# Query and key projections with half-head tiles, rotated between two tiles and placed by SBUF transfers

## What was changed

The exchanged weight tiles are dropped: 18 tiles of the mixer's input projection in place of 23. One query tile now holds the first halves of four heads, the next the second halves of the same four, so that there are two pairs for eight heads; VectorE forms the products between the two tiles and leaves both rotated halves in a staging tile, from which eight transfers on the SP queue bring them to the tile that attention reads. The key is one tile that holds both halves; its rotation multiplies across the partitions, and four transfers place it. There is one staging tile for all of these. A score matmul now waits for the transfers and no longer for VectorE's add.

```diff
+PAIRED = ((0, 1, 4, 5), (2, 3, 6, 7))
...
+        self.rst = view(r2, 16384 + 8 * TG, (2, SW), BF16)
...
+    def wait_roped(self, g, si):
+
+        S = self.S
+        for i in range(si + 1):
+            self.wait_ge(S.qmv[0, i], g.i)
+            self.wait_ge(S.qmv[1, i], g.i)
+            self.wait_ge(S.kmv[i], g.i)
...
-        self.wait_ge(S.rope, qkey)
+        self.wait_roped(g, qkey)
...
-    def rope_cos(self, g, j, s, u, r0):
+    def rope_a(self, g, t, s, u, r0):
+
         M, S, n = self.M, self.S, s.n
         self.wait_rel(r0)
         self.wait_ge(S.cos, g.i)
-        self.wait_ge(S.prj, (g.i, "a", j, s.idx))
+        self.wait_ge(S.prj, (g.i, "a", t, s.idx))
         self.e.tensor_tensor(out=M.rp[:, r0.i, 0:n], in0=M.bank[u.i][:, 0:n], in1=M.cosT[:, s.c0:s.c1], op=ALU.mult).then_inc(
-            S.rpm.h, S.rpm.tick((g.i, j, s.idx, 0)))
-
-    def rope_sin(self, g, j, s, u, r0, r1):
+            S.rpm.h, S.rpm.tick((g.i, t, s.idx, 0)))
+
+    def rope_b(self, g, t, s, ua, ub, r0, r1, st):
+
         M, S, n = self.M, self.S, s.n
-        dst = M.kT[:, 128 + s.c0:128 + s.c1] if j == 8 else M.qT[:, j, s.c0:s.c1]
+        a, b = M.bank[ua.i][:, 0:n], M.bank[ub.i][:, 0:n]
+        x, y = M.rp[:, r0.i, 0:n], M.rp[:, r1.i, 0:n]
+        cos, sin = M.cosT[:, s.c0:s.c1], M.sinT[:, s.c0:s.c1]
+        key = g.i, t, s.idx
         self.wait_rel(r1)
         self.wait_ge(S.sin, g.i)
-        self.wait_ge(S.prj, (g.i, "b", j, s.idx))
-        self.e.tensor_tensor(out=M.rp[:, r1.i, 0:n], in0=M.bank[u.i][:, 0:n], in1=M.sinT[:, s.c0:s.c1], op=ALU.mult).then_inc(
-            S.rpm.h, S.rpm.tick((g.i, j, s.idx, 1)))
-        self.wait_ge(S.rpm, (g.i, j, s.idx, 1))
-        self.e.tensor_tensor(out=dst, in0=M.rp[:, r0.i, 0:n], in1=M.rp[:, r1.i, 0:n], op=ALU.add).then_inc(
-            S.rope.h, S.rope.tick((g.i, j, s.idx)))
+        self.wait_ge(S.prj, (g.i, "b", t, s.idx))
+        self.e.tensor_tensor(out=y, in0=b, in1=sin, op=ALU.mult).then_inc(S.rpm.h, S.rpm.tick(key + (1,)))
+        self.wait_ge(S.rpm, key + (1,))
+        self.wait_rel(st)
+        self.e.tensor_tensor(out=M.rst[:, 0, 0:n], in0=x, in1=y, op=ALU.subtract).then_inc(S.rpm.h, S.rpm.tick(key + (2,)))
+        self.wait_ge(S.rpm, key + (2,))
+        self.e.tensor_tensor(out=x, in0=b, in1=cos, op=ALU.mult).then_inc(S.rpm.h, S.rpm.tick(key + (3,)))
+        self.e.tensor_tensor(out=y, in0=a, in1=sin, op=ALU.mult).then_inc(S.rpm.h, S.rpm.tick(key + (4,)))
+        self.wait_ge(S.rpm, key + (4,))
+        self.e.tensor_tensor(out=M.rst[:, 1, 0:n], in0=x, in1=y, op=ALU.add).then_inc(S.rope.h, S.rope.tick(key))
+
+    def rope_k(self, g, s, u, r0, r1, st):
+
+        M, S, n = self.M, self.S, s.n
+        k, x, y = M.bank[u.i][:, 0:n], M.rp[:, r0.i, 0:n], M.rp[:, r1.i, 0:n]
+        cos, sin = M.cosT[:, s.c0:s.c1], M.sinT[:, s.c0:s.c1]
+        key = g.i, "k", s.idx
+        self.wait_rel(r0)
+        self.wait_rel(r1)
+        self.wait_rel(st)
+        self.wait_ge(S.cos, g.i)
+        self.wait_ge(S.sin, g.i)
+        self.wait_ge(S.prj, (g.i, "k", s.idx))
+        self.e.tensor_tensor(out=x, in0=k, in1=cos, op=ALU.mult).then_inc(S.rpm.h, S.rpm.tick(key + (0,)))
+        self.e.scalar_tensor_tensor(out=y[0:64], in0=k[64:128], scalar=-1.0, in1=sin[64:128], op0=ALU.mult, op1=ALU.mult).then_inc(
+            S.rpm.h, S.rpm.tick(key + (1,)))
+        self.e.tensor_tensor(out=y[64:128], in0=k[0:64], in1=sin[0:64], op=ALU.mult).then_inc(S.rpm.h, S.rpm.tick(key + (2,)))
+        self.wait_ge(S.rpm, key + (2,))
+        self.e.tensor_tensor(out=M.rst[:, 0, 0:n], in0=x, in1=y, op=ALU.add).then_inc(S.rope.h, S.rope.tick(key))
...
+    def rope_b(self, g, t, s, ua, ub, r0, r1, st):
+
+        M, S, n = self.M, self.S, s.n
+        sem = S.qmv[t, s.idx]
+        for i in range(2):
+            if i == 0:
+                self.wait_ge(S.rpm, (g.i, t, s.idx, 2))
+            else:
+                self.wait_ge(S.rope, (g.i, t, s.idx))
+            for o, h in enumerate(PAIRED[t]):
+                p = 64 * (h // 4) + 32 * i
+                self.e.dma_start(out=M.qT[p:p + 32, h % 4, s.c0:s.c1], in_=M.rst[32 * o:32 * o + 32, i, 0:n]).then_inc(
+                    sem.h, sem.tick(g.i, 16))
+
+    def rope_k(self, g, s, u, r0, r1, st):
+        M, S, n = self.M, self.S, s.n
+        sem = S.kmv[s.idx]
+        self.wait_ge(S.rope, (g.i, "k", s.idx))
+        if g.i == 1:
+            self.wait_ge(S.car, "kT")
+        for o, p in enumerate((0, 64, 32, 96)):
+            self.e.dma_start(out=M.kT[p:p + 32, 128 + s.c0:128 + s.c1], in_=M.rst[32 * o:32 * o + 32, 0, 0:n]).then_inc(
+                sem.h, sem.tick(g.i, 16))
...
-        def rope_unit(j, jp, s):
-            out = g.i == 1 and j == 8 and s.idx == 2
-
+        def stage():
+            self.stage = Use(0, self.stage)
+            return self.stage
+
+        def q_unit(t, s):
             def one(st):
-                get(j, jp)
+                get(2 * t, 2 * t + 1)
                 st["a"] = pbank()
                 st["r"] = slots()
-                U.project(g, ("a", j, s.idx), W[j], s.c0, s.c1, st["a"])
+                U.project(g, ("a", t, s.idx), W[2 * t], s.c0, s.c1, st["a"])
                 if s.idx == 2:
-                    st["wa"] = W.pop(j)
+                    ring.free(W.pop(2 * t), (S.prj, (g.i, "a", t, 2)))
 
             def two(st):
                 st["b"] = pbank()
-                U.project(g, ("b", j, s.idx), W[jp], s.c0, s.c1, st["b"])
+                U.project(g, ("b", t, s.idx), W[2 * t + 1], s.c0, s.c1, st["b"])
                 if s.idx == 2:
-                    ring.free(st["wa"], (S.prj, (g.i, "a", j, 2)))
-                    ring.free(W.pop(jp), (S.prj, (g.i, "b", j, 2)))
+                    ring.free(W.pop(2 * t + 1), (S.prj, (g.i, "b", t, 2)))
 
             def e1(st):
-                U.rope_cos(g, j, s, st["a"], st["r"][0])
-                st["a"].rel = S.rpm, (g.i, j, s.idx, 0)
+                U.rope_a(g, t, s, st["a"], st["r"][0])
 
             def e2(st):
                 r0, r1 = st["r"]
-                U.rope_sin(g, j, s, st["b"], r0, r1)
-                st["b"].rel = S.rpm, (g.i, j, s.idx, 1)
-                r0.rel = r1.rel = S.rope, (g.i, j, s.idx)
+                stg = stage()
+                U.rope_b(g, t, s, st["a"], st["b"], r0, r1, stg)
+                st["a"].rel, st["b"].rel = (S.rpm, (g.i, t, s.idx, 4)), (S.rpm, (g.i, t, s.idx, 3))
+                r0.rel = r1.rel = S.rope, (g.i, t, s.idx)
+                stg.rel = S.qmv[t, s.idx], g.i
+            return {}, [one, two], [e1, e2]
+
+        def k_unit(s):
+            out = g.i == 1 and s.idx == 2
+
+            def one(st):
+                get(4)
+                st["a"] = pbank()
+                st["r"] = slots()
+                U.project(g, ("k", s.idx), W[4], s.c0, s.c1, st["a"])
+                if s.idx == 2:
+                    ring.free(W.pop(4), (S.prj, (g.i, "k", 2)))
+
+            def e1(st):
+                r0, r1 = st["r"]
+                stg = stage()
+                U.rope_k(g, s, st["a"], r0, r1, stg)
+                st["a"].rel = S.rpm, (g.i, "k", s.idx, 2)
+                r0.rel = r1.rel = S.rope, (g.i, "k", s.idx)
+                stg.rel = S.kmv[s.idx], g.i
                 if out:
                     U.k_out(s, r0, r1)
                     r0.rel = r1.rel = S.rope, "kv32"
-            return {}, [one, two], [e1, e2]
+            return {}, [one], [e1]
 
         def qkv(s):
-            return [rope_unit(8, 9, s)] + [rope_unit(j, 4 + j, msubs[s.idx]) for j in range(4)] + [v_unit(s)]
+            return [k_unit(s)] + [q_unit(t, msubs[s.idx]) for t in range(2)] + [v_unit(s)]
...
-    def headp(h):
-        return np.concatenate([r(h * 64 + 32, h * 64 + 64), r(h * 64, h * 64 + 32)])
-
-    for hp in range(4):
-        tiles.append(np.concatenate([head(hp), head(hp + 4)]))
-    for hp in range(4):
-        tiles.append(np.concatenate([headp(hp), headp(hp + 4)]))
-    tiles.append(512 + r(128))
-    tiles.append(512 + np.concatenate([headp(0), headp(1)]))
+    def half(h, i):
+        return r(h * 64 + 32 * i, h * 64 + 32 * i + 32)
+
+    for t in range(2):
+        for i in range(2):
+            tiles.append(np.concatenate([half(h, i) for h in PAIRED[t]]))
+    tiles.append(512 + np.concatenate([half(h, i) for i in range(2) for h in range(2)]))
...
-    sind = np.concatenate([-sinv, sinv, -sinv, sinv], 0)
+    sind = np.concatenate([sinv, sinv, sinv, sinv], 0)
```

More of the change, by code:

```diff
@@ L120, in tensor_reduce, with tensor_tensor_reduce @@
         return self
+    def tensor_tensor_reduce(self, *a, **k):
+        return self
     def reciprocal(self, *a, **k):
@@ L166, in __init__ @@
         self.wd = din("wd", [4, 8, 2, 128, 1408])
-        self.wmi = din("wmi", [23, 128, 1024])
+        self.wmi = din("wmi", [18, 128, 1024])
         self.wmo = din("wmo", [8, 128, 1024])
@@ L293 @@
```

(34 more changed lines are left out.)

## The computation

```python
h = rmsnorm(x, g[1])
q, k, v, gate_b, gate_c, hc = jnp.split(h @ mix_w_in[i], SPLITS, axis=-1)
q = rope(q.reshape(b, l, N_Q_HEADS, HEAD_DIM), pos)     # 8 heads of 64
k = rope(k.reshape(b, l, N_KV_HEADS, HEAD_DIM), pos)    # 2 heads of 64

def rope(x, pos):
    ...
    x1, x2 = xf[..., :half], xf[..., half:]
    return jnp.concatenate([x1 * cos - x2 * sin, x2 * cos + x1 * sin], axis=-1)
```

## Where the time went without the edit

| | us |
|---|---|
| median of 3 runs (lowest to highest) | 2887.13 (2437.09 to 2887.62) |
| the profiled execution's own time | 2436.8 |
| its span, slowest core (all cores 2430.0 to 2434.8) | 2434.8 |
| PE busy, of the span | 2357.5 (97%) |
| DVE busy | 898.7 (37%) |
| ACT busy | 627.8 (26%) |
| chain that ended last | PE 87%, DVE 7%, issue 3% |

### Its profile

The page is one execution under the profiler, slowest core; times in us unless marked ns, Lnnn a source line. Parts: engine busy times, 40 slices in busy tenths (PEclk is TensorE's granted clock), DMA queues, the critical chain, the costliest instruction groups (busy, mean ns, idle before and its releaser), DMA issues.

```text
span 2434.2 us, 42600 instructions; the slowest of 8 cores (2430.0 to 2434.8 us)
## 1 busy us (share of the span) xinstructions
PE 2357.5 (97%) x15576; PEld 1488.9 (61%) x15576; DVE 898.7 (37%) x1818; ACT 627.8 (26%) x1468; POOL 290.2 (12%) x512
## 2 busy tenths in 40 slices
PE   7999999999999998999999999989999999989998
PEld 3555655666666665666656665556666666656665
DVE  3222587422242235222432248762224322452224
ACT  4111154311121214212231114432111211151111
POOL 0001143001000100000000013400010001020010
PEclk9999999999999999999999999999999999999999
DMA  7437432444535342444564434354343544324442
GB/s 159 82 65 135 62 45 43 75 75 70 83 62 87 64 76 40 94 70 78 103 150 68 90 60 70 54 71 75 67 68 62 88 71 68 64 49 78 68 72 74
DMA packets 68265, 184.80 MB, mean 76 GB/s; under 512 B 9600, under 2 KB 18112, under 8 KB 67776
## 3 DMA queue, kind: packets, MB, share of 16 engines
q0 software_dynamic: 53424, 157.18, 39.9%
q1 hardware_dynamic: 14640, 24.90, 3.5%
HBM read 329.25 MB, written 11.99 MB: 140 GB/s over the span
## 4 chain that ended last, share of the span: by engine, by line
PE 87%; DVE 7%; issue 3%; ACT 1%; DMA 1%; POOL 0%; DVEq 0%; SPq 0%; ACTq 0%; POOLq 0%
PE ps_gupair L304 69%; PE ps_bk L304 18%; DVE sb_hT L697 2%; DVE sb_rp L764 1%; DVE sb_st L796 1%; DMA sb_wring<-wgu 1%; DMA sb_xs<-xin 0%; DVE sb_xs L705 0%; PE ps_bk L410 0%; DVE sb_xs L670 0%; POOL sb_reg L918 0%; ACT sb_rp L524 0%; DVE sb_rp L760 0%; DVE sb_ovl L746 0%; DVEq L274 0%
## 5 line engine op out<-in xcount | busy, mean ns | idle before, releaser
L304 PE MATMUL ps_gupair<-sb_hT,sb_wring 128*128 128x384 bf16 (+4 forms) x8688 | 1337.3, 317 | 13.7 <-DVE sb_xs L871 5.3
L304 PEld LDWEIGHTS ps_gupair<-sb_hT,sb_wring 128*128 128x128 bf16 x8688 | 851.5, 98 | 494.7 <-issue 27.6
L663 DVE TENSOR_TENSOR sb_ovl<-sb_rp,ps_gupair 128x384 bf16<-128x384 f32 (+4 forms) x528 | 278.7, 528 | 967.9 <-PE ps_gupair L304 962.5
L505 ACT ACTIVATE sb_rp<-ps_gupair 128x384 f32<-128x384 f32 (+4 forms) x528 | 247.6, 470 | 994.8 <-PE ps_gupair L304 994.6
L304 PE MATMUL ps_bk<-sb_ovl,sb_wring 128*128 128x384 bf16 (+4 forms) x2304 | 373.3, 315 | 2.0 <-DVE sb_xs L865 2.0
L304 PE MATMUL ps_gupair<-sb_ovl,sb_wring 128*128 128x384 bf16 (+4 forms) x2304 | 373.3, 315 | 1.1 <-DVE sb_xs L670 0.5
L304 PEld LDWEIGHTS ps_bk<-sb_ovl,sb_wring 128*128 128x128 bf16 x2304 | 225.1, 98 | 127.5 <-issue 3.4
L304 PEld LDWEIGHTS ps_gupair<-sb_ovl,sb_wring 128*128 128x128 bf16 x2304 | 225.2, 98 | 126.3 <-issue 1.7
L899 POOL DMA_DIRECT2D sb_wring<-wgu x176 | 93.2, 531 | 1228.7 <-PE ps_gupair L304 1108.3
L524 ACT ACTIVATE sb_rp<-sb_xs 128x384 f32<-128x384 f32 (+4 forms) x168 | 84.2, 501 | 430.2 <-DVE sb_xs L670 430.2
L697 DVE SCALAR_TENSOR_TENSOR sb_hT<-sb_xs,sb_cst,ps_bk 128x384 bf16<-128x384 f32 (+4 forms) x280 | 146.8, 583 | 25.7 <-ACT ps_bk L534 25.4
(11 more groups left out here) (126 smaller groups left out, 837.4 us busy)
## 6 DMA issues: line engine op xcount, KB each, us to landing
sb_wring<-wgu POOLq DMA_DIRECT2D x176, 512.0 KB, 5.6
sb_wring<-wd POOLq DMA_DIRECT2D x128, 352.0 KB, 5.5
sb_wring<-wmi POOLq DMA_DIRECT2D x46, 256.0 KB, 5.5
sb_wring<-wmo POOLq DMA_DIRECT2D x16, 256.0 KB, 5.0
sb_xs<-xin SPq DMA_DIRECT2D x4, 768.0 KB, 17.8
y_main<-sb_xs SPq DMA_DIRECT2D x8, 384.0 KB, 2.5
sb_xs<-xin SPq DMA_DIRECT2D x4, 400.0 KB, 8.1
sb_xs<-xin SPq DMA_DIRECT2D x1, 1536.0 KB, 9.3
```

Of the source, the lines that this page charges most:

```text
L304: return self.e.matmul(out, lhsT=lhsT, rhs=rhs, start=start, stop=stop)
L505: self.e.activation(out=M.rp[:, sl.i, 0:n], in_=M.bank[ug.i][:, 0:n], func=AF.Silu).then_inc(S.silu.h, S.silu.tick((g.i, f, j, s.idx)))
L663: self.e.tensor_tensor(out=M.aT[:, j, s.c0:s.c1], in0=M.rp[:, sl.i, 0:n], in1=M.bank[uu.i][:, 0:n], op=ALU.mult).then_inc(S.a.h, S.a.tick( ...
```

## Measured

Slower: a run takes 2.1% more time than it did.

The changed kernel took 2486.2 us, against 2437.6 us before: the ratio is 1.0206, with a 95% interval of 1.0192 to 1.022. It is slower clear of the noise; whether by more than 2% the interval leaves open. (These times and those of the experiments are medians of the executions that no lower clock on a whole die disturbed; the plain median of before, 2662.57 us in that comparison, has such disturbed ones in it.)

A forecast was written before the change was run, and what follows sets the result against it. VectorE was taken to set much of the mixer's pace: group 0 minus 4 to 5 us, group 1 plus 2, part 0 perhaps 2 lost per group, about nothing in sum; 2439 us against 2437, range 2422 to 2458.

The forecast's parts named there:

- three landings of some 2.5 us per group: Part 0: key and two query units pass one staging tile in turn; no gain, perhaps 2 us lost per group.
- VectorE's wait for the one staging tile: Part 0: counted within the perhaps 2 us lost per group while weights load; beside attention no such wait was counted.
- The rival that the forecast named: Weight traffic holds each of 18 staged units some 4 us more, VectorE waits: 2510 us; chance of slower 0.04.
- Eight steps for twelve: Group 0's attention: four query, two key and two value steps, paced by VectorE, take 45 us for 57.
- group 0 was to gain 4 to 5 us: Group 0's mixer: shorter query, key and value steps less plus 7 for moved convolution units, net minus 4 to 5.
- the stretch with the convolution units: Group 0: four convolution units, alone at the end at about 4.2 us, move into 6.0 us attention steps: plus 7.
- Group 1 would lose 2 us: Group 1's mixer, whose last convolution units had run beside the sample tokens' attention: plus 2 us expected.
- TensorE's 44 us: Mixer: 30 projections removed at 1.47 us each, 1.8% of the time, the most the change can give; 2393 us at best.

## Looking back

### Why the prediction was wrong

The forecast was 2439 us, within 2422 to 2458, next to no change. The changed kernel took 2486.2 us where 2437.6 us was measured before, a ratio of 1.0206 (1.0192 to 1.022), so slower by some 50 us. **The main cause is the transfers that put the rotated halves in place: with them alone left out, and VectorE writing the halves straight into the tiles that attention reads, the kernel took 2446.7 us, so they cost 40 of the 50 us.**

- *The step that failed: for part 0, three landings of some 2.5 us per group between VectorE's work, perhaps 2 us lost in each.* The forecast priced a transfer by its landing, and the landing of a 24 KB transfer was indeed 1.8 us in the median. It left out the issue. The SP queue issues them one after the other at 0.575 us in the median, and there are 20 per part: 2.9 us for the key and 11.5 us for the two query units of part 0. Part 0 took 23.9 and 30.4 us, where 16.5 and 16.0 had been: 22 us lost for the 4 allowed. Without the transfers it took 13.3 and 14.9 us. With one transfer in place of four for each staged half, the same bytes in 5 issues, the kernel took 2464.6 us: about half of the transfers' cost is their number. The Trainium skill (DMA: Bandwidth & Descriptors, Rules for kernel authors) asks for small transfers to be coalesced and for one 128-partition transfer in place of two to disjoint halves of the partitions; the run with 5 issues agrees, 22 us better. The same page (Anatomy of one DMA — SWDGE (gpsimd) path) puts the fixed cost of a DMA issued from GpSimd at about 2.0 us; these were issued from SP, and their landings of 1.8 us in the median lie near it. The landing was not the term that was wrong.
- *VectorE's wait for the one staging tile was put at next to nothing.* In part 0 the forecast had it within the 2 us, in the steps beside attention it had none. The trace of the changed kernel has 27.8 us of VectorE's idle time ahead of the write into that tile (14.3 us for the key's transfers, 13.5 us for the query units'), 17.5 us of it in part 0 of the two groups and 10.3 us beside attention; with two tiles used in turn the kernel took 2466.1 us, 20 us better. The two remedies were not tried together. The chain is issue, landing, tile free, next rotation, and shortening any link helps.
- *Landing under load.* The rival that the forecast named, weight traffic that holds every staged unit 4 us longer, came true in a few places, not for all 18 units: in part 0 of group 1 the key's transfers fell among loads of 512 KB, landed after up to 8.1 us, and VectorE waited 9.19 us. In part 2 of both groups single landings took up to 5.8 and 5.5 us beside loads of 256 KB, and VectorE waited 4.59 and 4.2 us ahead of the second pair. The median of all stayed at 1.8 us.
- *Eight steps for twelve would take 45 us in place of 57.* From the first score maximum to the ninth they took 56.2 us in group 0 with the transfers (316.1 to 372.3 us) and 46.8 us without them, so the arithmetic of VectorE's operations was right within 2 us, for a kernel without the transfers. Behind part 0, group 0 was to gain 4 to 5 us by it. Without the transfers it lost 1 us there: the eight steps saved 9 us where the forecast had 12, and the stretch with the convolution units grew by 10 us (68.6 for 58.2) where it had 7.
- *Group 1 would lose 2 us.* Without the transfers group 0's mixer was as long as before (131.0 against 131.4 us) and group 1's 10.9 us longer (151.7 against 140.8). The number of attention steps stayed; four steps that had carried query units now carry convolution units. The eight query, key and value steps saved 8.3 us against twelve (46.7 for 55.0), the ten steps with a convolution unit took 27.5 us more than six (63.3 for 35.8), and the sample tokens' attention, with two convolution units beside it in place of six, gave 8.3 us back (25.0 for 33.4). With the four units put back to where they had been, and four empty steps in their place, the kernel took 2448.9 us, no less: the four empty steps took 5.41 us and more each, at a granted clock of 0.58, and the sample tokens' attention was back at 33.7 us. That the PSUM banks, into which TensorE accumulates, have a part in these 10 us is argued from the waits, not tried: without the transfers TensorE waited 13.2 + 7.4 = 20.6 us for VectorE's fifth operation on a pair, up to which a bank of the pair is held, a wait that is not among the eleven longest of the kernel before.
- *TensorE's 44 us.* The forecast rightly did not count them in full. Computing each query and key projection twice cost 14 us with the transfers in (2500.1 against 2486.2 us) and 16 us without them (2462.9 against 2446.7 us): about a third of the 44 us was on the path. (44 us takes thirty projections at the 1.47 us of one with 384 columns; those with 272 and 320 took 1.09 and 1.25 us, which makes it about 41.) Summed up from the runs without the transfers: the new rotation, the banks held longer and the moved units +26 us together, five projections fewer per part -16, transfers +40. How the 26 us split was not tried.
- *The clock.* In part 0 and the query steps the granted clock fell to 0.73 and 0.80 once TensorE had waited for landings. That is a consequence: without the transfers it was 1.00 and 0.93 there in group 0 (0.96 and 0.87 in group 1), although TensorE had no more work. With the projections doubled it rose to 0.86 and 0.88 in the query steps of the two groups, and the time still grew. It makes the way out of each wait longer: behind one, forty value matmuls took 4.43 us at a granted clock of 0.50, for 2.39 us before the change. How much of the 40 us it carries was not separated.

### What to carry to other kernels

Price a chain of small transfers by issues times the time of one issue on its queue, then landing, then the wait for the buffer; look at who must hold still until it is through. Before counting work taken off the busiest engine, ask what it ran beside: only a third of TensorE's saving was on the path here, and an attention step with nothing beside it took 5.41 us at a granted clock of 0.58, longer than one that carried a query unit (4.78 us). When units move, count what each stretch costs with and without them, between the same two points of the program. When an operation comes to need two tiles at once, look at how long both accumulator banks are held.

### What the runs showed of the hardware

- A transfer from SBUF to SBUF of 24 KB, 32 partitions of 768 bytes, took 0.575 us in the median to issue on the SP queue (up to 1.35 us); one of 128 partitions took 0.465 us, so four times the bytes cost no more to issue. The small ones landed after 1.8 us (queries) and 1.9 us (key) in the median, those of 128 partitions after 1.9 and 2.4 us.
- Small transfers on the SP queue landed after 8.1 us (9.6 us with 128 partitions) while two loads of 512 KB and three of 256 KB were under way, although those had been issued from another engine (GpSimd).
- VectorE took 0.57 to 0.58 us for an operation on 64 partitions x 400 elements, as for one on 128 partitions: the key's two half-tile products saved no time.
